# GpSimd makes the low part of every third weight tile in the four feed-forwards

## The chip, the cores and the metric

The kernel runs on one core of one Trainium2 chip. The time is the device time of one execution in microseconds (us); the time before is the median of three runs. The profile is one profiled execution. Five engines work beside each other: TensorE (PE, with its weight loads shown apart as PEld), VectorE (DVE), ScalarE (ACT), GpSimd (POOL) and SyncE (SP), which here only issues the loads of the weights.

## The reference: what is computed

A sequence of 256 positions of width 1024 passes through two blocks, all in float32. The first block has two layers, each with a feed-forward, a mixer (an RWKV time mix in layer 0, a differential attention in layer 1) and a second feed-forward. The second block has two attentions with gates and a sparse expert layer over 128 x 128 experts (PEER). The change touches the four feed-forwards of the first block:

```python
D_MODEL = 1024; SEQ = 256; D_FF = 2816
def swiglu(h, w_in, w_out):
    gate, up = jnp.split(h @ w_in, 2, axis=-1)
    return (jax.nn.silu(gate) * up) @ w_out

x = x + 0.5 * swiglu(rms_norm(x, ffn_norm[l, 0]), ffn_w_in[l, 0], ffn_w_out[l, 0])   # ffn00, ffn10
...
x = x + 0.5 * swiglu(rms_norm(x, ffn_norm[l, 1]), ffn_w_in[l, 1], ffn_w_out[l, 1])   # ffn01, ffn11
```

## The kernel before, in words

All weights are cut into tiles of 128 partitions x 1024 float32 (512 KB each), numbered 0, 1, 2, ... over the whole program in the order of their use (table `STAGES`). Each tile is multiplied in two parts: a high part (the value rounded to the type fp32r, tile `tile_high`) and a low part (what the rounding left, `tile_low`). A tile n goes through a pipeline:

- SP loads it into raw slot n mod 4 (`load_tile`, line 158), after the low part of tile n-4 has been made, since that reads the slot.
- ACT makes the high part in slot n mod 3 (`split_high`, line 173), after TensorE has used tile n-3.
- The low part is raw minus high, in slot n mod 3: on DVE (`split_low`, line 185), or on POOL (`split_low_on_pool`, line 197) where `on_pool(n)` holds. In the kernel before that is every n divisible by 3 from the second block on.
- TensorE waits for the low part (`take`) and multiplies.

The order on each engine is that of the code: every engine has one program (`vector_program`, `pool_program`, ...) that calls one function per stage. In those, calls of `split_low(k, upto)` say up to which tile DVE makes low parts before it goes on; a tile that is POOL's is skipped there. POOL's counter is its own: `split_low_on_pool(k, upto)` makes all of POOL's tiles that are due up to `upto`, one after the other.

A feed-forward has 66 tiles: for each of 22 groups f of 128 hidden features a gate tile, an up tile and a down tile. They are used in the order gate 0, up 0, gate 1, up 1, down 0, gate 2, up 2, down 1, ..., down 20, down 21. `tensor_ffn` multiplies gate and up tiles with both parts of the activations `hT` side by side (lines 275, 276 and 279) and the down tiles with `ffn_hidden_high` and `ffn_hidden_low` (lines 235 to 237). For each f ACT takes half of the gate sum and of the up sum out of PSUM (lines 472, 476), makes silu (479) and the rounded hidden values (484). DVE adds the halves (498, 502: one input in PSUM), multiplies them (506) and makes `ffn_hidden_low` (510), the last two with both inputs in SBUF. `split_low` calls stand between them.

Each feed-forward starts with a norm (`vector_norm`, `pool_norm`, `scalar_norm`, `tensor_norm`): ACT sums the squares of two halves of x, DVE makes a mean (354), POOL its inverse root (384, twice), DVE and ACT scale (356, 340), DVE then runs `split_low(k, base + 3)`, which makes those low parts of the first three tiles that are still missing, TensorE turns x (316), and DVE with ACT makes the four pieces of `hT` in both parts (370 from PSUM, 345 on ACT, 364 with both inputs in SBUF). TensorE can't start before the last 364.

The first tiles of the four feed-forwards are 0 (ffn00), 98 (ffn01), 180 (ffn10) and 262 (ffn11), so with every third n the tiles of POOL would be: gate 0 and then the up tiles in ffn00, up 0 and then the down tiles in ffn01, gate 0 and the up tiles in ffn10, the gate tiles from gate 1 on in ffn11.

Of the kernel before, what the change touches and what calls it, by code (L numbers as in the profile page):

```python
# [54 lines left out]
def offsets(table):  # L55
    out, at = {}, 0
    for name, n in table:
        out[name] = (at, at + n)
        at += n
    return out, at  # L60


FIRST, N_TILES = offsets(STAGES)
COL_AT, N_COLS = offsets(COLS)
CONST_AT, N_CONSTS = offsets(CONSTS)
POOL_FROM, POOL_SHARE = FIRST["in_q_a"][0], 3


def on_pool(n):

    return n >= POOL_FROM and n % POOL_SHARE == 0


def ffn_tile(f, what):
# [86 lines left out]
def low_made(k, n):  # L161
    return (k.pool_low_made if on_pool(n) else k.tile_low_made).at(n)
# [15 lines left out]
def split_low(k, upto):  # L178

    vector = k.vector  # L180
    while k.low_at < min(upto, N_TILES):
        n = k.low_at
        if not on_pool(n):
            vector.wait_ge(*k.tile_high_made.at(n))
            vector.tensor_tensor(k.low[:, n % SLOTS, :], k.raw[:, n % RAW_SLOTS, :],  # L185
                                 k.high[:, n % SLOTS, :].bitcast(F32), ALU.subtract).then_inc(*k.tile_low_made.mark(n))
        k.low_at += 1


def split_low_on_pool(k, upto):  # L190

    pool = k.pool
    while k.pool_low_at < min(upto, N_TILES):
        n = k.pool_low_at
        if on_pool(n):
            pool.wait_ge(*k.tile_high_made.at(n))
            pool.tensor_tensor(k.low[:, n % SLOTS, :], k.raw[:, n % RAW_SLOTS, :],  # L197
                               k.high[:, n % SLOTS, :].bitcast(F32), ALU.subtract).then_inc(*k.pool_low_made.mark(n))
        k.pool_low_at += 1
# [179 lines left out]
def pool_norm(k, s):  # L379
    pool = k.pool  # L380
    for tb in range(TB):
        ss = k.small[:, tb:tb + 1]
        pool.wait_ge(*k.mean_made.at((s, tb)))
        pool.tensor_tensor(ss, ss, k.minus_half[:, 0:1], ALU.pow).then_inc(*k.root_made.mark((s, tb)))  # L384
# [181 lines left out]
def rows_of(quarter, n=1):  # L566
    return slice(quarter * SMALL, (quarter + n) * SMALL)
# [819 lines left out]
def pool_rwkv(k):  # L1387
    pool, r = k.pool, k.room["rwkv"]
    pool_norm(k, "rwkv")

    pool.wait_ge(*k.lora_used.at("g2"))
    pool.wait_ge(*k.decays.at("sums"))
    for quarter in range(1, QUARTERS):
        pool.wait_ge(*k.constant_made.now())
        pool.memset(r["TIT"][rows_of(quarter), :, 0:quarter * SMALL], 0.0).then_inc(*k.constant_made.mark("TIT_zero"))
    pool.wait_ge(*k.constant_made.now())
    inverse = r["u"](11)[:, D:2 * D]
    pool.memset(inverse, 0.0).then_inc(*k.constant_made.mark())
    pool.wait_ge(*k.constant_made.now())
    pool.memset(inverse[:, 0:SMALL * SMALL:SMALL + 1], 1.0).then_inc(*k.constant_made.mark("unit"))  # L1400
    pool.wait_ge(*k.scaled.at("k'"))
    pool.wait_ge(*k.mix_low_made.at((2, 1)))
    pool.wait_ge(*k.features_out.at(("w_r", 3)))
    pool.tensor_tensor(r["rk"], r["rT"], r["kT"], ALU.mult).then_inc(*k.rk_made.mark("rk"))
    pool.wait_ge(*k.scaled.at("k"))
    pool.wait_ge(*k.rk_made.at("rk"))
    pool.memset(r["TI"][rows_of(0), :, SMALL:2 * SMALL], 0.0).then_inc(*k.constant_made.mark("TI_zero"))
    pool.wait_ge(*k.small_turned.at("TIT"))
    pool.wait_ge(*k.constant_made.now())
    for quarter in (2, 3, 0, 1):  # L1410
        rows = rows_of(quarter)
        pool.tensor_copy(r["TIT"][rows, :, rows], r["turned"][rows, :, :].rearrange("p i q -> p q i")).then_inc(
            *k.small_copied.mark("TIT"))
        pool.wait_ge(*k.small_copied.now())
    pool_factors(k, 0)
    for half in range(2):
        pool_head_root(k, 0, half)
    pool_factors(k, 1)
    for half in range(2):
        pool_head_root(k, 1, half)  # L1420


def pool_head_root(k, tb, half):
    var = head_stats(k.room["rwkv"], half)[1]
    k.pool.wait_ge(*k.y_normed.at(("var", tb, half)))
    k.pool.tensor_tensor(var, var, k.minus_half[:, 0:8], ALU.pow).then_inc(*k.y_root.mark((tb, half)))


def pool_factors(k, tb):

    pool, r, done = k.pool, k.room["rwkv"], k.factors_made
    g_of, y2 = r["g_tok"][:, tb, :], r["y2"]
    pool.wait_ge(*k.loaded["ln"].at("ln"))
    pool.wait_ge(*k.scaled.at("bonus"))
    pool.wait_ge(*k.v_out.at(("w_v", tb, 1)))
    if tb:
        pool.wait_ge(*k.y_made.at((0, 1)))
    else:
        pool.wait_ge(*k.per_head_done.at(("w", 0, 1)))
    pool.tensor_tensor(by_head(y2), by_head(r["v_tok"][:, tb, :]), spread(r["bonus"][:, tb * HEADS:(tb + 1) * HEADS], HD),  # L1440
                       ALU.mult).then_inc(*done.mark())
    pool.wait_ge(*done.now())
    pool.tensor_tensor(y2, y2, r["ln"][:, D:2 * D], ALU.add).then_inc(*done.mark())
    pool.wait_ge(*done.now())
    pool.tensor_tensor(y2, y2, g_of, ALU.mult).then_inc(*done.mark())
    pool.wait_ge(*done.now())
    pool.tensor_tensor(g_of, g_of, r["ln"][:, 0:D], ALU.mult).then_inc(*done.mark(tb))
# [15 lines left out]
def pool_root(k, ss, heads, made, key, done):  # L1463
    k.pool.wait_ge(*made.at(key))
    k.pool.tensor_tensor(ss, ss, k.minus_half[:, 0:heads], ALU.pow).then_inc(*done.mark(key))  # L1465
# [77 lines left out]
def pool_kv(k):  # L1543
    r = k.room["kv"]
    pool_norm(k, "kv")
    for g in range(2):
        for tb in range(TB):
            pool_root(k, r["ss"](tb, g), 8, k.keys_summed, (tb, g), k.keys_root)
# [257 lines left out]
def pool_diff(k):  # L1806
    r = k.room["diff"]
    pool_norm(k, "diff")
    for g in range(2):
        for tb in range(TB):  # L1810
            pool_root(k, r["ss"](tb, g), 8, k.keys_summed, ("q", tb, g), k.keys_root)
    for half in range(2):
        for tb in range(TB):
            pool_root(k, r["out_ss"](tb, half), 4, k.out_summed, (tb, half), k.out_root)
# [430 lines left out]
def pool_mix2(k):  # L2245
    r = k.room["mix2"]
    first = FIRST["in_q_a"][0]
    pool_norm(k, "mix2")
    split_low_on_pool(k, first + 3 + SLOTS)
    for tb in range(TB):  # L2250
        pool_root(k, r["ss"](tb), 8, k.qa_summed, tb, k.qa_root)
    split_low_on_pool(k, first + 5 + SLOTS)
    for tb in range(TB):
        pool_root(k, r["key_ss"](tb), 2, k.qa_summed, ("k", tb), k.qa_root)
    split_low_on_pool(k, FIRST["peer_q"][0])
# [410 lines left out]
def pool_peer(k):  # L2666
    pool_norm(k, "peer")
    split_low_on_pool(k, N_TILES)
# [47 lines left out]
def pool_program(k):  # L2716
    k.pool.wait_ge(*k.constant_made.at("minus_half"))
    k.pool.wait_ge(*k.loaded["ident"].at("ident"))
    pool_norm(k, "ffn00")
    pool_rwkv(k)  # L2720
    pool_norm(k, "ffn01")
    pool_kv(k)
    pool_norm(k, "ffn10")
    pool_diff(k)
    pool_norm(k, "ffn11")
    pool_mix2(k)
    pool_peer(k)

# [55 lines left out]
def program(nc, A, out, stack, tables):  # L2784
# [163 lines left out]
    scalar_program(k)  # L2948
    vector_program(k)
    pool_program(k)  # L2950


# [104 lines left out]
```

## Time and profile before

| | |
|---|---|
| time, median of 3 runs | 2407.72 us (2406.58 to 2408.39) |
| the profiled execution's own time | 2408.31 us |
| its span, first to last instruction | 2406.7 us |
| PE / PEld busy | 2237.6 / 1944.5 us |
| DVE busy | 1599.6 us |
| ACT busy | 1099.7 us |
| POOL busy | 353.9 us |

Busy times of different engines lie beside each other. The profile has a page (busy times, slices of the span, the chain of work that ended last, costliest groups) and answers about its trace: a timeline (start, duration, engine, line, what is written and read, and in brackets how long the engine had been idle and who ended that), sums over windows, and lists of who waited for whom. Times in it count from the start of the span. In the timeline an engine's instructions overlap a little at their ends: the next one starts up to 0.1 us before the last one's shown end.

```profile
PE   7997979889998999779999878999999999999999
DVE  5667693566666666856665765798557668988454
POOL 0000102200000000100003112222222222222232
```

Each digit is the busy share of one of 40 slices in tenths. POOL is all but idle in the first half, in which the feed-forwards lie (about 17 to 204, 507 to 694, 760 to 947 and 1071 to 1258 us).

### The profile page before, as it was taken

The numbers are of one execution on the slowest core, as the hardware profiler recorded it, in microseconds if no ns is written. First come the engines' busy times: TensorE is split into PE (matmuls) and PEld (weight loads), VectorE is DVE, ScalarE is ACT, GpSimd is POOL, SyncE is SP. The second block draws the span as 40 slices with busy tenths as digits, with TensorE's granted clock in tenths as the row PEclk, the third lists the DMA queues.
The fourth block names the chain that finished last, engine by engine and source line by source line (L and its number), as shares of the span: only waits on it lengthen the run. The fifth ranks groups of instructions, "written<-read, shape, count | busy, mean of one in ns | idle before, by whom it ended". The sixth has DMA issues, their size and how long they took to land.

```text
span 2406.7 us, 34988 instructions
## 1 busy us (share of the span) xinstructions
PE 2237.6 (93%) x14026; PEld 1944.5 (81%) x14026; DVE 1599.6 (66%) x2643; ACT 1099.7 (46%) x1619; POOL 353.9 (15%) x168
## 2 busy tenths in 40 slices
PE   7997979889998999779999878999999999999999
PEld 6887769878877887568878667998999997887887
DVE  5667693566666666856665765798557668988454
ACT  5554532155554555545554764444433333333443
POOL 0000102200000000100003112222222222222232
PEclk9998995799999999779999888999999999999999
DMA  5665130056644664226655224444444443443554
GB/s 188 191 191 169 54 132 10 1 150 191 188 154 150 186 190 163 70 79 193 188 189 176 88 70 155 171 160 157 166 159 149 141 150 132 146 152 115 197 189 156
DMA packets 96655, 352.12 MB, mean 146 GB/s; under 512 B 10880, under 2 KB 11776, under 8 KB 96048
## 3 DMA queue, kind: packets, MB, share of 16 engines
q1 hardware_dynamic: 96496, 349.90, 44.4%
q8 instruction: 112, 1.84, 0.3%
q14 instruction: 47, 0.39, 0.0%
HBM read 348.81 MB, written 1.05 MB: 145 GB/s over the span
## 4 chain that ended last, share of the span: by engine, by line
PE 79%; DVE 15%; ACT 3%; issue 2%; POOL 1%; DMA 0%; SPq 0%; ACTq 0%; DVEq 0%
PE psum L235 16%; PE psum L237 15%; PE psum L236 15%; PE psum L276 14%; PE psum L275 6%; PE psum L2353 4%; DVE tile_low L185 3%; PE psum L864 2%; PE psum L316 1%; ACT tile_high L173 1%; PE psum L279 1%; POOL small L1465 1%; DVE hT L364 1%; DVE peer_active L2551 1%; PE psum L630 1%
## 5 line engine op out<-in xcount | busy, mean ns | idle before, releaser
L185 DVE TENSOR_TENSOR tile_low<-raw_tiles,tile_high 128x1024 fp32r<-128x1024 f32 x543 | 676.9, 1249 | 437.9 <-ACT tile_high L173 435.7
L173 ACT ACTIVATE tile_high<-raw_tiles 128x1024 fp32r<-128x1024 f32 x650 | 686.0, 1056 | 572.2 <-PE psum L237 572.1
L276 PE MATMUL psum<-hT,tile_high 128*128 128x512 f32 x1408 | 497.3, 397 | 11.0 <-DVE hT L364 11.0
L197 POOL TENSOR_TENSOR tile_low<-raw_tiles,tile_high 128x1024 fp32r<-128x1024 f32 x107 | 269.4, 2518 | 838.8 <-ACT tile_high L173 838.8
L235 PE MATMUL psum<-hT,tile_high 128*128 128x256 f32 x1280 | 372.8, 291 | 11.7 <-DVE tile_low L185 6.4
L236 PE MATMUL psum<-hT,tile_high 128*128 128x256 f32 x1280 | 365.7, 286 | 0.0
L237 PE MATMUL psum<-hT,tile_low 128*128 128x256 f32 x1280 | 365.4, 285 | 0.0
L235 PE MATMUL psum<-tile_high,hT 128*128 128x512 f32 (+1 forms) x848 | 344.7, 407 | 17.3 <-DVE mix_arena L2190 8.8
L275 PE MATMUL psum<-hT,tile_low 128*128 128x256 f32 x1232 | 345.9, 281 | 0.0
L237 PE MATMUL psum<-tile_high,hT 128*128 128x512 f32 (+1 forms) x848 | 334.5, 394 | 0.0
L236 PE MATMUL psum<-tile_low,hT 128*128 128x512 f32 (+1 forms) x848 | 333.9, 394 | 0.0
L276 PEld LDWEIGHTS psum<-hT,tile_high 128*128 128x128 f32 x1408 | 260.7, 190 | 62.5 <-DVE ffn_norm L370 12.3
L235 PEld LDWEIGHTS psum<-hT,tile_high 128*128 128x128 f32 x1280 | 250.4, 196 | 14.3 <-issue 13.0
L236 PEld LDWEIGHTS psum<-hT,tile_high 128*128 128x128 f32 x1280 | 249.4, 195 | 0.0
L237 PEld LDWEIGHTS psum<-hT,tile_low 128*128 128x128 f32 x1280 | 248.9, 194 | 0.0
L275 PEld LDWEIGHTS psum<-hT,tile_low 128*128 128x128 f32 x1232 | 234.9, 191 | 8.4
L235 PEld LDWEIGHTS psum<-tile_high,hT 128*128 128x128 f32 x848 | 164.1, 194 | 56.2 <-issue 12.5
L237 PEld LDWEIGHTS psum<-tile_high,hT 128*128 128x128 f32 x848 | 162.3, 191 | 35.6
L236 PEld LDWEIGHTS psum<-tile_low,hT 128*128 128x128 f32 x848 | 163.3, 193 | 31.2
L384 POOL TENSOR_TENSOR small<-small,minus_half 128x1 f32<-128x1 f32 x18 | 13.8, 765 | 877.0 <-DVE small L354 877.0
L235 PE MATMUL psum<-tile_high,ffn_hidden_high 128*128 128x512 f32 x352 | 139.3, 396 | 2.5 <-DVE ffn_hidden_low L510 2.5
L236 PE MATMUL psum<-tile_low,ffn_hidden_high 128*128 128x512 f32 x352 | 139.0, 395 | 0.0
(343 smaller groups left out, 2894.2 us busy)
## 6 DMA issues: line engine op xcount, KB each, us to landing
raw_tiles<-ffn_in_dram SPq DMA_DIRECT2D x176, 512.0 KB, 3.7
raw_tiles<-peer_u_dram SPq DMA_DIRECT2D x128, 512.0 KB, 3.5
raw_tiles<-peer_v_dram SPq DMA_DIRECT2D x128, 512.0 KB, 3.5
raw_tiles<-ffn_out_dram SPq DMA_DIRECT2D x88, 512.0 KB, 3.5
raw_tiles<-w_kv_dram SPq DMA_DIRECT2D x16, 512.0 KB, 3.5
raw_tiles<-in_gates_dram SPq DMA_DIRECT2D x16, 512.0 KB, 3.4
raw_tiles<-peer_q_dram SPq DMA_DIRECT2D x16, 512.0 KB, 4.2
raw_tiles<-w_k_dram SPq DMA_DIRECT2D x8, 512.0 KB, 3.6
```

The lines of the kernel that those rows point to most:

```text
L173: scalar.activation(k.high[:, n % SLOTS, :], k.raw[:, n % RAW_SLOTS, :], ACT.Copy).then_inc(*k.tile_high_made.mark(n))
L185: vector.tensor_tensor(k.low[:, n % SLOTS, :], k.raw[:, n % RAW_SLOTS, :], k.high[:, n % SLOTS, :].bitcast(F32), ALU.subtract).then_inc(*k ...
L197: pool.tensor_tensor(k.low[:, n % SLOTS, :], k.raw[:, n % RAW_SLOTS, :], k.high[:, n % SLOTS, :].bitcast(F32), ALU.subtract).then_inc(*k.p ...
L235: k.tensor.matmul(out, still[0], moving[0], start=first, stop=False)
L236: k.tensor.matmul(out, still[0], moving[1], start=False, stop=False)
L237: return k.tensor.matmul(out, still[1], moving[0], start=False, stop=last)
L275: k.tensor.matmul(ps[:, 0:T], low[:, c, :], both[:, c, 0, :], start=False, stop=False, skip_group_check=True)
L276: ins = k.tensor.matmul(ps, high[:, c, :], both[:, c, :, :], start=(c == 0), stop=(c == KC - 1), skip_group_check=True)
L279: k.tensor.matmul(ps[:, 0:T], low[:, c, :], both[:, c, 0, :], start=False, stop=False, skip_group_check=True)
L316: ins = k.tensor.transpose(ps[:, c * P:(c + 1) * P], src[:, c * P:(c + 1) * P], k.ident)
L864: ins = tensor.matmul(ps[:, i * HD:(i + 1) * HD], lhs, rhs, start=(j == 0), stop=(j == len(todo) - 1))
L2353: ins = tensor.matmul(ps[:, :, n], r["i_hot"](q)[:, :, n], r["j_gates"](q)[:, w, :, n], start=(w == 0), stop=(w == PARTS - 1))
```

## The change

`on_pool` now also holds for every third tile of the four feed-forwards, and POOL's program gets a call of `split_low_on_pool` behind each feed-forward's norm. 88 low parts, 22 in each feed-forward, move from DVE to POOL. SP and TensorE wait for them on POOL's semaphore. Nothing else in the programs changes; all lines below line 71 move down by one.

```diff
@@ on_pool
-    return n >= POOL_FROM and n % POOL_SHARE == 0
+    fed = any(FIRST[s][0] <= n < FIRST[s][1] for s in ("ffn00", "ffn01", "ffn10", "ffn11"))
+    return (fed or n >= POOL_FROM) and n % POOL_SHARE == 0
@@ pool_program
     pool_norm(k, "ffn00")
+    split_low_on_pool(k, FIRST["ffn00"][1])
     pool_rwkv(k)
     pool_norm(k, "ffn01")
+    split_low_on_pool(k, FIRST["ffn01"][1])
     pool_kv(k)
     pool_norm(k, "ffn10")
+    split_low_on_pool(k, FIRST["ffn10"][1])
     pool_diff(k)
     pool_norm(k, "ffn11")
+    split_low_on_pool(k, FIRST["ffn11"][1])
     pool_mix2(k)
```

POOL's order from the start to the first work of the RWKV stage, before:

```order
L384 ISA
L384 TENSOR_TENSOR small<-small,minus_half 128x1 x4
L1395 MEMSET rwkv_arena 32x32x32
L1395 MEMSET rwkv_arena 32x32x64
L1395 MEMSET rwkv_arena 32x32x96
L1398 MEMSET rwkv_arena 128x1024
```

and now:

```order
L385 ISA
L385 TENSOR_TENSOR small<-small,minus_half 128x1 x2
L198 TENSOR_TENSOR tile_low<-raw_tiles,tile_high 128x1024 x22
L385 TENSOR_TENSOR small<-small,minus_half 128x1 x2
L1396 MEMSET rwkv_arena 32x32x32
L1396 MEMSET rwkv_arena 32x32x64
```

The 22 low parts of ffn00, the first of them tile 0's, stand behind the two roots of its norm and ahead of those of the RWKV norm.

DVE's order in the norm of ffn00 and its first group, before:

```order
L354 TENSOR_SCALAR small<-small 128x1 x2
L356 TENSOR_SCALAR ffn00_norm<-x,small 128x1024
L185 TENSOR_TENSOR tile_low<-raw_tiles,tile_high 128x1024 x3
L370 TENSOR_TENSOR ffn00_norm<-psum,cols 128x4x128 x2
L364 TENSOR_TENSOR hT<-ffn00_norm,hT 128x4x128
```

and now:

```order
L355 TENSOR_SCALAR small<-small 128x1 x2
L357 TENSOR_SCALAR ffn00_norm<-x,small 128x1024
L186 TENSOR_TENSOR tile_low<-raw_tiles,tile_high 128x1024 x2
L371 TENSOR_TENSOR ffn00_norm<-psum,cols 128x4x128 x2
L365 TENSOR_TENSOR hT<-ffn00_norm,hT 128x4x128
```

DVE makes two of the first three low parts (tiles 1 and 2) where it made three.

DVE's order from the stage w_kv into the norm of ffn10, before:

```order
L185 TENSOR_TENSOR tile_low<-raw_tiles,tile_high 128x1024 x3
L1525 TENSOR_SCALAR kv_shared<-psum,cols 128x4x128 x2
L354 TENSOR_SCALAR small<-small 128x1 x2
L356 TENSOR_SCALAR ffn10_norm<-x,small 128x1024
L185 TENSOR_TENSOR tile_low<-raw_tiles,tile_high 128x1024 x2
L370 TENSOR_TENSOR ffn10_norm<-psum,cols 128x4x128 x2
L364 TENSOR_TENSOR hT<-ffn10_norm,hT 128x4x128
```

and now:

```order
L186 TENSOR_TENSOR tile_low<-raw_tiles,tile_high 128x1024 x2
L1526 TENSOR_SCALAR kv_shared<-psum,cols 128x4x128 x2
L355 TENSOR_SCALAR small<-small 128x1 x2
L357 TENSOR_SCALAR ffn10_norm<-x,small 128x1024
L186 TENSOR_TENSOR tile_low<-raw_tiles,tile_high 128x1024 x2
L371 TENSOR_TENSOR ffn10_norm<-psum,cols 128x4x128 x2
L365 TENSOR_TENSOR hT<-ffn10_norm,hT 128x4x128
```

The low part that has gone is the last of the three ahead of line 1525, tile 180's; the two inside the norm (tiles 181 and 182) stay where they were, and tile 180's comes on POOL behind the norm's second root, at the same time as they do.

## Rows read from the trace of the kernel before

**Rows 1.** Windows: start:end, length, busy of PE PEld DVE ACT POOL, clock, DMA
```profile
30.00:200.00 170.00, 170.00 (x894) 144.70 (x893) 108.20 (x144) 88.73 (x144) 0.00 (x0) 1.00 0.62 192
```
**Rows 2.** Waits of PE in ffn01, 507 to 696 us: total, times, longest
```profile
PE psum L276 <- DVE hT L364: 2.3, 1, 2.3
PE psum L235 <- DVE ffn_hidden_low L510: 0.6, 1, 0.6
```
**Rows 3.** Timeline within ffn00: start, us, engine, line, what, times, idle before
```profile
61.58 1.05 ACT L173 ACTIVATE tile_high<-raw_tiles 128x1024 fp32r<-128x1024 f32 x1
...
64.61 1.05 ACT L173 ACTIVATE tile_high<-raw_tiles 128x1024 fp32r<-128x1024 f32 x1
...
66.83 0.42 DVE L510 TENSOR_TENSOR ffn_hidden_low<-ffn_act,ffn_hidden_high 128x256 fp32r<-128x256 f32 x1
...
66.86 0.27 PE L279 MATMUL psum<-hT,tile_low 128*128 128x256 f32 x1
...
69.64 0.28 PE L279 MATMUL psum<-hT,tile_low 128*128 128x256 f32 x1
```
**Rows 4.** The tile tile_low, POOL's part: duration ns min/median/max, first and last start
```profile
L197 POOL TENSOR_TENSOR tile_low<-raw_tiles,tile_high x107: 2351/2418/3702, 1263.1 to 2391.7; 128x1024 fp32r<-128x1024 f32 x107
```
**Rows 5.** Timeline, DVE and POOL in the norm of the PEER stage
```profile
1486.62 1.23 DVE L185 TENSOR_TENSOR tile_low<-raw_tiles,tile_high 128x1024 fp32r<-128x1024 f32 x1
...
1489.16 1.47 DVE L364 TENSOR_TENSOR hT<-peer_active,hT 128x512 fp32r<-128x512 f32 x1
...
1486.88 3.20 POOL L197 TENSOR_TENSOR tile_low<-raw_tiles,tile_high 128x1024 fp32r<-128x1024 f32 x1
```
**Rows 6.** Timeline, DVE and POOL inside the PEER stage
```profile
1692.27 1.23 DVE L2551 TENSOR_TENSOR peer_active<-peer_active,peer_iota 128x1024 f32<-128x1024 f32 x1
1693.41 3.40 DVE L185 TENSOR_TENSOR tile_low<-raw_tiles,tile_high 128x1024 fp32r<-128x1024 f32 x1
...
1692.81 2.92 POOL L197 TENSOR_TENSOR tile_low<-raw_tiles,tile_high 128x1024 fp32r<-128x1024 f32 x1 [5.71 <-ACT tile_high L173]
```
**Rows 7.** Timeline, norm of ffn00, ACT, DVE and POOL
```profile
8.46 2.93 ACT L173 ACTIVATE tile_high<-raw_tiles 128x1024 fp32r<-128x1024 f32 x3
...
9.53 3.50 DVE L185 TENSOR_TENSOR tile_low<-raw_tiles,tile_high 128x1024 fp32r<-128x1024 f32 x3
12.94 1.28 DVE L370 TENSOR_TENSOR ffn_norm<-psum,cols 128x512 f32<-128x512 f32 x2
...
8.81 0.99 POOL L384 TENSOR_TENSOR small<-small,minus_half 128x1 f32<-128x1 f32 x1 [0.30 <-DVE small L354]
```
**Rows 8.** Timeline, norm of ffn01 and its first group; the last row from the chain
```profile
501.85 1.23 DVE L185 TENSOR_TENSOR tile_low<-raw_tiles,tile_high 128x1024 fp32r<-128x1024 f32 x1
...
504.98 0.68 DVE L370 TENSOR_TENSOR ffn_norm<-psum,cols 128x512 f32<-128x512 f32 x1
...
517.03 1.05 ACT L173 ACTIVATE tile_high<-raw_tiles 128x1024 fp32r<-128x1024 f32 x1
...
520.56 0.23 PE psum L235
```
**Rows 9.** Timeline, norm of ffn10, DVE and POOL
```profile
752.93 2.35 DVE L185 TENSOR_TENSOR tile_low<-raw_tiles,tile_high 128x1024 fp32r<-128x1024 f32 x2
755.20 1.28 DVE L370 TENSOR_TENSOR ffn_norm<-psum,cols 128x512 f32<-128x512 f32 x2
...
752.43 0.99 POOL L384 TENSOR_TENSOR small<-small,minus_half 128x1 f32<-128x1 f32 x1 [0.49 <-DVE small L354]
```
**Rows 10.** Timeline, norm of ffn11, DVE and POOL
```profile
1068.32 0.68 DVE L364 TENSOR_TENSOR hT<-ffn_norm,hT 128x512 fp32r<-128x512 f32 x1
...
1065.07 0.99 POOL L384 TENSOR_TENSOR small<-small,minus_half 128x1 f32<-128x1 f32 x1 [0.49 <-DVE small L354]
```
**Rows 11.** Windows behind the norms of ffn01 and ffn10, columns as Rows 1
```profile
509.00:512.00 3.00, 3.00 (x11) 2.51 (x10) 0.00 (x0) 0.07 (x1) 0.00 (x0) 0.50 0.00 0
760.00:765.00 5.00, 5.00 (x16) 4.32 (x17) 0.47 (x1) 0.00 (x0) 0.00 (x0) 0.50 0.01 3
```

## The prediction

> **What bounds the kernel now.** I began with the busy times (table of the profile): PE 2237.6 of 2406.7 us, DVE 1599.6, ACT 1099.7, POOL 353.9. DVE is the second busiest, so relieving it looks useful; whether it is depends on who waits for whom. The sums over windows come next: in a stretch of 170 us inside ffn00 PE is busy for 170.00 us, at full clock, DVE for 108.2 [rows 1]. So in a feed-forward's steady part nothing can be gained by a freer DVE. Third, the list of PE's waits in ffn01 has two lines, each one wait: 2.3 us at the start, for the last piece of `hT`, and 0.6 us at the end, for the last `ffn_hidden_low` [rows 2]. The other three feed-forwards have the same two. The question is thus what the change does (a) to the slack of the steady part and (b) to the four norms, where DVE's work is on the path that sets the end.
>
> **The steady part: covered, 0 us.** DVE loses 88 low parts; nothing waits for the time that frees. POOL gains 88 at 2.42 us, with ends 2.35 and 3.70 [rows 4]. One group of three tiles takes PE 8.4 us, one POOL tile per group fills 2.4 of them. The tightest is an up tile (ffn00, ffn10): ACT's high part starts at 64.61 and is out at 65.66, and POOL ends near 68.1; PE comes to that tile at 69.6 [rows 3], slack 1.5 us, of which PE's earlier weight load takes some 0.2. A gate tile (ffn11): high part out at 62.63, POOL's low at 65.1, PE there at 66.6 to 66.9 [rows 3], slack 1.5. A down tile follows the same way. The load of tile n+4 is issued 1.2 us later than before, behind POOL's tile; it is wanted by ACT a good 9 us after issue and lands 3.7 us after it (page, DMA issues), so SP's queue takes it. Upper end: if every POOL tile took its 3.70, the slack would be 65.66 + 3.70 = 69.4, just met.
>
> **POOL and DVE keep each other out.** This is the price in the norms. In the PEER norm POOL begins a low part at 1486.88, while DVE makes one (until 1487.85): POOL's takes 3.20 instead of 2.4 and ends at 1490.08. DVE's line 364 starts at 1489.16 and ends at 1490.63, 0.55 after POOL, lasting 1.47 [rows 5] where it lasts 0.68 undisturbed [rows 10]. And inside PEER, POOL begins at 1692.81, in the middle of DVE's instruction of 1692.27; it ends at 1695.73, and DVE's next (1693.41, 3.40 us) ends 1.08 behind it [rows 6]. So an instruction of DVE with both inputs in SBUF runs either before or after POOL's, and POOL, once waiting, goes in between two of DVE's. The Trainium skill says it as a rule (page "SBUF — State Buffer", section "Who interferes with whom"): the port pair that GpSimd and VectorE share is an exclusive lock, not shared bandwidth. It speaks against this change; the rows agree. What it leaves open is who gets the pair when both wait; if DVE did, the ffn10 term below would be 0.8 and the sum about 3.3.
>
> In the steady part this only moves covered work: `ffn_hidden_low` (line 510, 66.83 before [rows 3]) ends some 0.3 behind POOL, at 68.4; PE wants it a tile (2.8) after 69.6, at 72.4.
>
> **ffn00: +1.3.** Before, DVE makes three low parts from 9.53 and turns to line 370 at 12.94 [rows 7]. ACT has the high parts of tiles 0 to 2 out at about 9.5, 10.5 and 11.4 (three in 2.93 us from 8.46) [rows 7]. POOL's second root ends at 9.80 [rows 7], so POOL starts tile 0 then and holds until 12.17; DVE's tile 1, ready at 10.5, ends 1.08 later at about 13.2, tile 2 after 1.14 more, and line 370 starts near 14.27. 14.27 - 12.94 = 1.33. Lower end: without the holding DVE would be through with tile 2 at 12.6, a gain of 0.3.
>
> **ffn01: +0.8 and +0.3.** Tile 99 is POOL's. The order is that of the PEER norm: second root, POOL asks while DVE makes its one low part (501.85 [rows 8], against 1486.62 [rows 5]). POOL then ends 1490.08 - 1486.62 = 3.46 after that start, at 505.31, line 364 at 505.86, and the next line 370 would start 0.08 before, at 505.78 instead of 504.98 [rows 8]: 0.80. Then the first group: ACT makes the high part of tile 102, the first down tile, only at 517.03 to 518.08, behind a table load; POOL has the low at 520.48, and line 510, kept out meanwhile, ends 0.28 later at 520.76 (+0.14 to PE), where PE came to that tile at 520.56 [rows 8]: 0.34. Ends 0 and 1.1 for the two, if nothing or all is paid.
>
> **ffn10: +2.2.** DVE makes tiles 181 and 182 from 752.93 and reaches line 370 at 755.20. POOL's root ends at 753.42 [rows 9], in the middle of tile 181's low part. As in rows 6, POOL goes in between: DVE's second starts at 754.07, lasts 3.40, and line 370 comes at 754.07 + 3.33 = 757.40. 757.40 - 755.20 = 2.20. The other end is DVE first: POOL from 755.2 to 757.5, line 364 kept out, +0.8. I take 2.2, since POOL asks in the middle of DVE's instruction, as in rows 6.
>
> **ffn11: 0.** Tile 264 is POOL's, from 1066.05 (root 1065.07 + 0.99) to 1068.4. DVE's own low part of it falls away, but line 370 waits for PE's turned x anyway; line 364, at 1068.32 [rows 10], is kept out for 0.1 us at most.
>
> **Feed-forward ends: 0.** The 0.6 [rows 2] hangs on ACT's high part and DVE's low part of the next stage's first tile, and on line 510. None moves.
>
> **TensorE's clock: +0.5.** Behind the norms PE runs at 0.50 of its clock (1.2 GHz): through 509 to 512 in ffn01, 760 to 765 in ffn10 [rows 11]. A longer idle stretch ahead can lengthen such a stretch; from 3 to 5 us at half speed costs 1.0. I take half of one such step, ends -0.7 and +2. The Trainium skill (page "TensorE: Matmul & The Clock Gate", Part 1) says that how many matmuls run slow at a start varies from run to run, which would make this term scatter; no run here shows two executions.
>
> Sum: 1.33 + 0.80 + 0.34 + 2.20 + 0 + 0.5 = 5.2 us. On the profiled execution's own 2408.3 us (span 2406.7 and 1.6 around it) that is 2413.5; that execution lies 0.6 above the median of the runs, 2407.7, so I predict 2412.9.
>
> **Rivals.**
> 1. DVE keeps its turn (its own instructions first, POOL's behind). ffn10 costs 0.8 instead of 2.2, the rest as above: +3.8 with the clock, 2411.5. For it: no row shows the contest in a norm with two low parts. Against: rows 6.
> 2. The steady part has less slack than I read: POOL's tile is kept waiting by DVE (up to 1.3 us, the 3.70 of rows 4) and comes later than 69.6 for PE. If each of the 88 tiles cost PE 0.2 us, that is 17.6 us on top: about 2430. It decides from a stretch of more than 1.3 us. Against: in the group the POOL tile starts when DVE idles or reads PSUM.
> 3. The other side: the norms gain. DVE has one low part less ahead of line 370 in ffn00, and the POOL tile falls where DVE works from PSUM or waits. Place: the norm of ffn00, price at most 12.6 - 12.94 = -0.3, the other norms 0, so 2407.4: not slower. It decides if DVE's tile 1 isn't held beyond 10.7. Against: POOL starts 0.7 us before that tile's high part is out. A gain of over 4.8 us has no place at all: the four end waits together are 4 x 0.6 = 2.4.
>
> **Chances and range.** Forecast 0.60, rival 1 0.17, rival 2 0.08, rival 3 0.12, and 0.03 for what I haven't seen. About 0.2% (4.8 us, to 2412.5) is what a measurement of this kernel can tell from no change, and my forecast lies right above it: of its 0.60 I give 0.40 to slower and 0.20 to within. Rival 1 gives 0.14 within, 0.03 slower; rival 2 all slower; rival 3 0.10 within, 0.02 faster; the rest 0.01 each. Slower 0.52, within 0.45, faster 0.03. The range runs from 2407.8, which leaves out rival 3 and a little more, to 2417.5 (all upper ends: 5.2 + 1.5 of clock + 0.3, and room for a small part of rival 2).
>
> **What the changed profile would show.** In the norms: POOL's low part from 9.8 and DVE's first low part lasting 2.7 us in ffn00; a 1.47 us line 364 in ffn01; a 3.40 us low part in ffn10; PE's waits for `hT` longer by those sums. In the steady part: PE busy throughout, no wait for POOL, line 510 lasting up to 2.8 us in ffn00 and ffn10. I am wrong if PE waits for POOL's `tile_low` in every group (then rival 2), or if the starts of PE behind the norms don't move (then rival 3).

## The result, and the profile after

The changed kernel takes 2412.0 us (median of 31 runs), the kernel before 2406.6 us in as many runs beside it. The ratio is 1.0021, 95% interval 1.0016 to 1.0027: slower by 5.1 us (3.9 to 6.5). The prediction was 2412.9 us and 5.2 us slower; that its time is 0.9 us too high is due to its base, the median of three runs (2407.7), which 31 runs put at 2406.6. The profiled execution took 2413.6 us with a span of 2411.9, against 2408.3 and 2406.7 before.

The first part of the page of the changed kernel, and the two groups of low parts (out<-in, count | busy, mean ns of one | idle before):

```profile
PE 2238.7 (93%) x14026; PEld 1945.4 (81%) x14026; DVE 1580.2 (66%) x2555; ACT 1101.1 (46%) x1619; POOL 567.0 (24%) x256
...
L186 DVE TENSOR_TENSOR tile_low<-raw_tiles,tile_high 128x1024 fp32r<-128x1024 f32 x455 | 572.5, 1260 | 363.9 <-ACT tile_high L174 362.1
L198 POOL TENSOR_TENSOR tile_low<-raw_tiles,tile_high 128x1024 fp32r<-128x1024 f32 x195 | 482.5, 2475 | 1368.4 <-ACT tile_high L174 1368.4
```

88 low parts have left DVE, over 104 us of its work (676.9 to 572.5 us), and yet DVE's busy time fell by 19 us alone. Nearly all of the rest is line 511, the old 510, which makes `ffn_hidden_low` and is busy for 82 us more. The costliest groups of DVE from 20 to 1262 us, in the changed kernel:

```profile
L186 DVE TENSOR_TENSOR tile_low<-raw_tiles,tile_high 128x1024 fp32r<-128x1024 f32 x240 | 299.0, 1248 | 108.6 <-ACT tile_high L174 107.3
L511 DVE TENSOR_TENSOR ffn_hidden_low<-ffn_act,ffn_hidden_high 128x256 fp32r<-128x256 f32 x88 | 119.2, 1354 | 27.4 <-ACT ffn_hidden_high L485 27.4
```

The kernel before had 37.0 us, 420 ns each, for the same 88 instructions. Nothing in them changed: they stand on the engine while POOL works, and the trace counts that as busy. In ffn00 and in ffn10 20 of the 22 are held so, to 2.3 or 2.4 us each, in ffn01 one, in ffn11 none.

PE's waits, by who ended them, in the stretches of ffn00, ffn01, ffn10 and ffn11 (total, times, longest; the answers to [rows 2]):

```profile
PE psum L277 <- DVE hT L365: 4.4, 1, 4.4
PE psum L236 <- DVE ffn_hidden_low L511: 0.6, 1, 0.6
...
PE psum L277 <- DVE hT L365: 3.1, 1, 3.1
PE psum L236 <- DVE ffn_hidden_low L511: 1.0, 2, 0.6
...
PE psum L277 <- DVE hT L365: 5.3, 1, 5.3
...
PE psum L277 <- DVE hT L365: 2.5, 1, 2.5
```

The waits for `hT` were 3.1, 2.3, 3.2 and 2.4 us. They grew by 1.3, 0.8, 2.1 and 0.1; ffn01 has a second wait, of 0.4. That is 4.7 us of the 5.2 by which the span grew.

DVE and POOL in the norms of ffn00, ffn01 and ffn10 in the timeline (start, us, engine, line; they answer [rows 7, 8, 9]):

```profile
10.36 3.88 DVE L186 TENSOR_TENSOR tile_low<-raw_tiles,tile_high 128x1024 fp32r<-128x1024 f32 x2 [1.08 <-ACT tile_high L174]
14.15 1.28 DVE L371 TENSOR_TENSOR ffn_norm<-psum,cols 128x512 f32<-128x512 f32 x2
...
9.65 2.36 POOL L198 TENSOR_TENSOR tile_low<-raw_tiles,tile_high 128x1024 fp32r<-128x1024 f32 x1
...
503.54 1.23 DVE L186 TENSOR_TENSOR tile_low<-raw_tiles,tile_high 128x1024 fp32r<-128x1024 f32 x1
...
506.07 1.48 DVE L365 TENSOR_TENSOR hT<-ffn_norm,hT 128x512 fp32r<-128x512 f32 x1
...
503.79 3.20 POOL L198 TENSOR_TENSOR tile_low<-raw_tiles,tile_high 128x1024 fp32r<-128x1024 f32 x1
...
756.50 4.52 DVE L186 TENSOR_TENSOR tile_low<-raw_tiles,tile_high 128x1024 fp32r<-128x1024 f32 x2
760.95 1.28 DVE L371 TENSOR_TENSOR ffn_norm<-psum,cols 128x512 f32<-128x512 f32 x2
...
756.97 2.97 POOL L198 TENSOR_TENSOR tile_low<-raw_tiles,tile_high 128x1024 fp32r<-128x1024 f32 x1
```

In ffn00 DVE's two low parts take 3.88 us, more than the three before did (3.50). In ffn01 line 365 takes 1.48 in place of 0.69. In ffn10 the same two low parts take 4.52 in place of 2.35: POOL's went in between them.

The steady part, the same stretch as [rows 1] and a group as in [rows 3]:

```profile
30.00:200.00 170.00, 170.00 (x897) 144.82 (x896) 124.07 (x125) 88.75 (x145) 48.19 (x20) 1.00 0.62 190
...
67.45 2.43 DVE L511 TENSOR_TENSOR ffn_hidden_low<-ffn_act,ffn_hidden_high 128x256 fp32r<-128x256 f32 x1 [0.67 <-ACT ffn_hidden_high L485]
...
67.19 2.41 POOL L198 TENSOR_TENSOR tile_low<-raw_tiles,tile_high 128x1024 fp32r<-128x1024 f32 x1 [5.95 <-ACT tile_high L174]
```

PE is busy for all 170 us as before. In ffn00 DVE is now busier (124.07 against 108.20 us) with 19 instructions fewer.

### The profile page after: what moved, and what is told of

Same layout as the page of the kernel before. It is cut to its first block, busy times and chain, and to the rows that moved or that the text cites. A ratio compares the mean times of both kernels' runs of the same rounds, so it can differ in the third digit from the quotient of the medians.

```text
span 2411.9 us, 34988 instructions
## 1 busy us (share of the span) xinstructions
PE 2238.7 (93%) x14026; PEld 1945.4 (81%) x14026; DVE 1580.2 (66%) x2555; ACT 1101.1 (46%) x1619; POOL 567.0 (24%) x256
## 4 chain that ended last, share of the span: by engine, by line
PE 79%; DVE 15%; ACT 4%; issue 2%; POOL 1%; DMA 0%; SPq 0%; ACTq 0%; DVEq 0%
PE psum L236 16%; PE psum L238 15%; PE psum L237 15%; PE psum L277 14%; PE psum L276 6%; PE psum L2354 4%; DVE tile_low L186 4%; PE psum L865 2%; PE psum L317 1%; ACT tile_high L174 1%; PE psum L280 1%; POOL small L1466 1%; DVE hT L365 1%; DVE peer_active L2552 1%; PE psum L631 1%
## 5 line engine op out<-in xcount | busy, mean ns | idle before, releaser
L186 DVE TENSOR_TENSOR tile_low<-raw_tiles,tile_high 128x1024 fp32r<-128x1024 f32 x455 | 572.5, 1260 | 363.9 <-ACT tile_high L174 362.1
L198 POOL TENSOR_TENSOR tile_low<-raw_tiles,tile_high 128x1024 fp32r<-128x1024 f32 x195 | 482.5, 2475 | 1368.4 <-ACT tile_high L174 1368.4
L238 PE MATMUL psum<-tile_high,ffn_hidden_low 128*128 128x512 f32 x352 | 139.0, 395 | 0.0
```

Of the source, the lines that this page charges most:

```text
L238: return k.tensor.matmul(out, still[1], moving[0], start=False, stop=last)
```

## The experiments

Ratios are against the kernel before, timed beside each. All diffs but those of e5, e7, e8 and e9 are against the changed kernel.

**e1: only the four tiles that fall into norms.**

```diff
-    fed = any(FIRST[s][0] <= n < FIRST[s][1] for s in ("ffn00", "ffn01", "ffn10", "ffn11"))
+    fed = n in (0, 99, 180, 264)
```

> Only the four tiles of the change that POOL makes inside a norm are moved (0, 99, 180, 264); the other 84 stay on DVE. Theory (POOL and DVE keep each other out in the norms, and that is all the change costs): nearly the whole loss, +4.3 us (1.3 + 0.8 + 2.2 + 0), and PE's waits for hT as in the changed kernel: 4.4, 3.1, 5.3 and 2.5 us. Rival (the loss comes from the 84 tiles of the steady part): +0 to +0.5 us and waits of 3.1, 2.3, 3.2, 2.4 as before.

Measured: 1.0018 (1.0008 to 1.0027), +4.3 us (1.9 to 6.5). PE's waits for `hT` in the four feed-forwards:

```profile
PE psum L277 <- DVE hT L365: 4.4, 1, 4.4
...
PE psum L277 <- DVE hT L365: 3.1, 1, 3.1
...
PE psum L277 <- DVE hT L365: 5.4, 1, 5.4
...
PE psum L277 <- DVE hT L365: 2.2, 1, 2.2
```

The waits grow by 1.3, 0.8, 2.2 and -0.2 us, 4.1 in all. Four instructions out of 88 carry nearly the whole loss.

**e2: the other 84.**

```diff
-    fed = any(FIRST[s][0] <= n < FIRST[s][1] for s in ("ffn00", "ffn01", "ffn10", "ffn11"))
+    fed = any(FIRST[s][0] + SLOTS <= n < FIRST[s][1] for s in ("ffn00", "ffn01", "ffn10", "ffn11"))
```

> The other 84 tiles on POOL, the first three tiles of each feed-forward on DVE as before. Theory: PE's waits behind the norms are those of before (3.1, 2.3, 3.2, 2.4), the wait at ffn01's first down tile (0.3 to 0.4 us) stays, time +0.3 us, within 1 of no change. Rival (steady part costs): +4 us or more.

Measured: 0.9992 (0.9983 to 1.0001). The waits for `hT` are 3.1, 2.3, 3.2 and 2.3, and ffn01's line is `ffn_hidden_low`: 1.0 in two waits, the 0.4 us at the first down tile among them. No loss, as the theory says. The -1.9 us isn't clear of noise: the interval runs from -4.1 to +0.2 us. In e2's profiled execution the part up to the end of ffn11 is 0.4 us shorter than before and the part behind it, which the change doesn't touch, 4.0 us (last section).

**e3: the same work on POOL, but earlier.** Tiles 99 and 180 alone are POOL's, and made ahead of the roots.

```diff
-    fed = any(FIRST[s][0] <= n < FIRST[s][1] for s in ("ffn00", "ffn01", "ffn10", "ffn11"))
+    fed = n in (99, 180)
...
+    split_low_on_pool(k, FIRST["ffn01"][0] + 2)
     pool_norm(k, "ffn01")
...
+    split_low_on_pool(k, FIRST["ffn10"][0] + 1)
     pool_norm(k, "ffn10")
```

> Tiles 99 and 180 on POOL, but ahead of the two roots of their norms, when their high parts are ready and DVE makes no low part; tiles 0 and 264 and all others of the feed-forwards on DVE. Theory (the coincidence costs, not POOL's speed or the later loads): 0 us, waits for hT 2.3 (ffn01) and 3.2 (ffn10) as before, in place of the 3.1 and 5.3 of the changed kernel. Rival (POOL's longer instruction or the load held back by it costs): +3 us, the waits as in the changed kernel.

Measured: 1.0002 (0.9993 to 1.0011); waits for `hT` 2.3 and 3.2. POOL and DVE around the norm of ffn10:

```profile
743.93 2.40 POOL L198 TENSOR_TENSOR tile_low<-raw_tiles,tile_high 128x1024 fp32r<-128x1024 f32 x1 [12.55 <-ACT tile_high L174]
...
752.09 2.35 DVE L186 TENSOR_TENSOR tile_low<-raw_tiles,tile_high 128x1024 fp32r<-128x1024 f32 x2
```

POOL is as slow as ever, only at 743.93, when DVE has nothing to do. The 2.1 us of ffn10 are gone. It is the meeting that costs, not POOL's duration. The loads held back by these two tiles go out earlier here too, so e3 by itself doesn't part the meeting from a late load. The changed kernel's trace does: there PE's added wait in these norms is for `hT`, behind the lengthened instructions of DVE, and not for a weight tile.

**e9: other work on POOL in the norms**, in the kernel before.

```diff
     pool_norm(k, "ffn01")
+    for i in range(3):
+        ...
+        k.pool.memset(k.apart, 0.0).then_inc(*k.apart_made.mark())
     pool_norm(k, "ffn10")
+        ... (the same three memsets)
     pool_norm(k, "ffn11")
+        k.pool.tensor_copy(k.apart[:, 384:768], k.apart[:, 0:384]).then_inc(*k.apart_made.mark())
+        ... (three times, as above)
```

> The kernel before, with other work on POOL behind the roots: three memsets of 128x768 in ffn01 and in ffn10, three copies of 128x384 SBUF to SBUF in ffn11; their results are not used. Theory A (any POOL instruction keeps DVE's two-input instructions out): DVE's low part or line 364 that falls on a memset lasts up to 0.7 us longer. Theory B (only a POOL instruction that reads SBUF does): beside the memsets DVE's times stay 1.23 and 0.68, and only the copies of ffn11 lengthen an instruction of DVE.

The timeline in the norms of ffn10 and ffn11:

```profile
753.14 2.35 DVE L185 TENSOR_TENSOR tile_low<-raw_tiles,tile_high 128x1024 fp32r<-128x1024 f32 x2
...
753.59 2.33 POOL L2730 MEMSET apart<- 128x768 f32 x3
...
1068.60 0.72 DVE L364 TENSOR_TENSOR hT<-ffn_norm,hT 128x512 fp32r<-128x512 f32 x1
...
1066.30 2.48 POOL L2735 COPY apart<-apart 128x384 f32<-128x384 f32 x3
```

Timed in one execution (2402.4 us). Three memsets lie right across DVE's two low parts, and these take 2.35 us as in [rows 9]. So POOL's being busy is not what holds DVE; theory A falls. The copies met line 364 only at their end (0.72 against 0.68 us), and otherwise a low part that had begun before them (1066.06, 1.23 us) and may have kept them out: too little to show that a read is what does it, so that half of B stays open.

**e4: how much slack the steady part has.** All 252 tiles from each feed-forward's fourth on go to POOL (`return fed or (n >= POOL_FROM and n % POOL_SHARE == 0)`, with `fed` as in e2).

> All tiles of the feed-forwards from the fourth on are POOL's (252 in place of 88), the first three DVE's. POOL is then busy 7.3 of the 8.4 us of a group. Theory (each low part has 1.3 us of slack or more, and line 510 another 3.7): the steady part still shows PE busy throughout, no wait for POOL beyond the first groups, time within 3 us of before. Rival (the 88 tiles were already near the edge; line 510, kept out by POOL's back-to-back instructions, becomes late): PE waits in every group, 0.3 us or more in each, +26 us or more.

Measured in one execution: 2409.3 us, against 2406.6 for the median of the runs before and 2408.3 for the profiled one. A window over ffn01, and POOL within ffn00:

```profile
510.00:690.00 180.00, 179.57 (x941) 152.81 (x941) 80.40 (x86) 93.44 (x151) 154.34 (x63) 0.99 0.60 180
...
66.81 4.95 POOL L198 TENSOR_TENSOR tile_low<-raw_tiles,tile_high 128x1024 fp32r<-128x1024 f32 x2 [0.62 <-ACT tile_high L174]
```

POOL is busy for 154 of 180 us, and PE still for 179.6. The only new waits are 0.4 us at the first down tile, in three of the four feed-forwards. So the steady part was further from the edge than the prediction's 1.5 us of slack made it look: that slack is met anew by each tile, and three tiles of 2.41 us still fit into a group of 8.4.

**e5, e6: DVE's low parts behind the last piece of `hT`**, in the kernel before and in the changed one.

```diff
@@ vector_norm
         *k.scaled_by_vector.mark((s, 0)))
-    split_low(k, ahead)
+    if s == "ffn00":
+        split_low(k, 1)
...
     if parts:
         low(*pieces[-1])
+    split_low(k, ahead)
```

> The kernel before, with DVE's low parts of the norms (all nine norms) moved behind the last piece of hT; in ffn00 tile 0's stays ahead. If DVE's place in the norm's path is what counts: a gain, 1.3 us in ffn00, 0.5 in ffn01, 1.5 in ffn10, 0 in ffn11 (there PE's turning sets the pace), and some 2 us in the other five norms: -5 us. Rival (the tiles are wanted as soon as hT is there, or the loads behind them come late): 0 or slower, with PE waits for tile_low behind the norms.

> The changed kernel with the same shift of DVE's low parts. POOL's low part in the norm then meets only one piece of DVE's work, line 364. Theory: the change's loss shrinks from 5 us to about 1.2 (0.4 in ffn01, 0.4 in ffn10, 0.3 at ffn01's first down tile), so e5 plus 1.2: -3.8 us against the kernel before. Rival (POOL's instruction costs its length wherever it stands): e5 plus 4 to 5 us, 0 against before.

Measured: e5 0.9980 (0.9971 to 0.9989), -4.8 us; e6 0.9988 (0.9979 to 0.9997), -2.9 us. PE's first product in ffn00 comes at 16.29 us in e5, at 17.57 before: 1.3 us earlier, as reckoned. The waits for `hT` at the start of the four feed-forwards are 1.8, 1.8, 1.8 and 2.4 us in e5, 3.1 us less in all, also as reckoned. The 2 us reckoned for the other five norms don't show in the trace: PE's waits for `hT` behind them (line 235) go from 3.7 to 3.3 us. So 3.5 of the 4.8 us have a place in the waits; the interval (2.7 to 7.0) allows that they are all. The rival falls: no wait for a low part is new behind a norm. The norm of ffn10 in e6:

```profile
758.18 1.15 DVE L366 TENSOR_TENSOR hT<-ffn_norm,hT 128x512 fp32r<-128x512 f32 x1
...
756.41 2.36 POOL L198 TENSOR_TENSOR tile_low<-raw_tiles,tile_high 128x1024 fp32r<-128x1024 f32 x1
```

With no low part of DVE's there, POOL's starts at once, and only one piece of `hT` meets its end: 1.15 in place of 0.69 us. The change then costs 1.9 us by the difference of the two ratios, each uncertain by 2 us either way, where it cost 5.1. PE's waits say it more sharply: 1.8, 2.2, 2.2 and 2.4 us for `hT` and 0.4 at ffn01's first down tile, 1.2 us more than in e5, as expected.

**e7: the order at the end of each feed-forward**, in the kernel before.

```diff
@@ scalar_ffn (vector_ffn with split_low likewise)
-        split_high(k, up + SLOTS + 1)
+        if f < FC - 1:
+            split_high(k, up + SLOTS + 1)
```

> The kernel before, but in the last group of each feed-forward ACT makes the rounded hidden values, and DVE ffn_hidden_low, ahead of the parts of the next stage's first tile. If the 0.6 us wait at each end hangs on that order: the four waits go, -2.4 us. If it hangs on silu and the sums ahead of it: the waits stay.

Measured: 0.9981 (0.9971 to 0.9991), -4.6 us. The four waits of [rows 2], second line, are gone. From PE's first product to the first update of x ffn01 takes 185.8 us where it took 186.6, and ffn11 gains the same 0.8; but ffn10 gains 0.5 and ffn00 0.1. That is 2.1 us in all in this execution, near the expected 2.4, which lies just inside the interval of the measured 4.6 (2.2 to 7.0).

**e8, e10: both shifts, without and with POOL's share of the steady part** (for e10 `fed` as in e2).

> The kernel before with both shifts: DVE's low parts behind the norm's last piece of hT, and the last group's hidden values ahead of the next stage's parts. If the two gains lie in different places, they add: -4.8 (measured for the first alone) and -2.4 to -4.5 (reckoned, and measured, for the second), 7 to 9 us faster than before, waits for hT about 2.4 us each or less and none at the ends. If they are the same slack, no more than 5.

> The same, with every third tile of the feed-forwards from the fourth on made by POOL (84 tiles, none in a norm). Theory (nothing waits for DVE in the steady part, POOL's share neither costs nor gains there): the time of e8 plus 0.3 us for ffn01's first down tile. Rival (a freer DVE does help somewhere, as the -1.9 us of e2 might be read): 2 us faster than e8.

Measured: e8 0.9961 (0.9948 to 0.9973), 2398.4 us; e10 0.9955 (0.9941 to 0.9969), 2395.7 us. The gains of e5 and e7 add. In e8 the waits for `hT` at the four starts are 1.8, 2.1, 2.2 and 2.4 us, and those at the ends are gone; together that is 4.9 us, and in what the rest of the gain consists isn't shown. To tell e8 from e10 both were timed again:

> e8 once more, beside e10, since their intervals overlap by far. Expected of e8: 0.996 of before, as in the first timing.

> Theory (POOL's 84 tiles of the steady part neither cost nor gain): within 1 us of e8. Rival (they gain, as e2's -1.9 us and the first timing's -1.4 us might be read): 2 us faster than e8.

Measured: 0.9968 (0.9956 to 0.9980), 2398.5 us, and 0.9954 (0.9941 to 0.9968), 2396.0 us. Both beat both kernels. Over the 11 runs of each, e10's mean is 1.9 us below e8's with a standard error of 1.1. That the share gains 2 us is likelier than not, and isn't shown; where it would gain stays open. The traces warn against reading it into the steady part: in e10's first profiled execution ffn01 and ffn10 took 185.0 and 184.3 us, with PE at full clock from their first product on, in e8's 185.8 and 185.9 with 3.4 us at half clock in each, and in e10's second 187.6 and 185.8.

## Why the prediction was right

- **Steady part, 0 us.** Right: PE is busy throughout, and e2 shows no loss for 84 of the 88 tiles. `ffn_hidden_low` is held as foreseen (2.43 us, ending 0.3 behind POOL), and covered.
- **POOL and DVE keep each other out.** Right, and it is the carrier of the result: e1 has the loss with four tiles, e3 has none with two of the same tiles at another time. The Trainium skill (page "SBUF — State Buffer", section "Who interferes with whom") names the exclusive lock. A sentence of the same page (section "SBUF: two separate sides") restricts it, against DVE instructions with two SBUF inputs, to GpSimd work that reads SBUF. e9's memsets, which read nothing and held nothing up, agree with that.
- **ffn00, 1.3 us.** The wait grew by 1.3; DVE came to its next step at 14.15, forecast 14.27, the root being 0.11 us early in this execution.
- **ffn01, 0.8 and 0.3.** Measured 0.8 and 0.4. Reading the term from the PEER norm, where before had the same order [rows 5], gave POOL's 3.20 us and line 365's 1.48 us nearly to the digit.
- **ffn10, 2.2.** Measured 2.1. This was the term with the far ends, 0.8 and 2.2. Rival 1 (DVE keeps its turn) falls: POOL took 2.97 us from 756.97, so it ended at 759.94, and DVE's second low part behind it, at 761.02. The rule by which the term was chosen, that POOL once waiting goes in between two of DVE's instructions, is not general. The 3.70 us of [rows 4] is a case against it in the trace of before:

```profile
1585.22 1.43 DVE L2530 TENSOR_TENSOR peer_active<-peer_active 128x256 f32<-128x256 f32 x4
...
1585.22 3.70 POOL L197 TENSOR_TENSOR tile_low<-raw_tiles,tile_high 128x1024 fp32r<-128x1024 f32 x1 [7.54 <-ACT tile_high L173]
```

  Four of DVE's instructions, with no semaphore wait between them in the code, end one after the other, and POOL's low part, 1.35 us longer than its 2.35 alone, has waited for all four. DVE's two low parts in the norm of ffn10 each have a semaphore wait ahead of them. Whether that is what lets POOL in was not tested. The prediction took it as left open who goes first. The Trainium skill (page "SBUF — State Buffer", section "Who interferes with whom") does tie it to the order of issue. In ffn10 the trace agrees, since POOL's tile (756.97) was issued ahead of DVE's second low part; at 1585.22 it doesn't, since POOL's came after three of DVE's that started behind it (the last at 1586.23).
- **ffn11, 0, and the ends, 0.** Measured 0.1 and 0.
- **The clock, 0.5.** The size fits by chance rather than by insight. The windows of the changed kernel behind the norms of ffn01 and ffn10 (columns as in [rows 11]):

```profile
510.00:514.00 4.00, 3.91 (x12) 3.43 (x13) 0.69 (x1) 0.01 (x1) 0.00 (x0) 0.50 0.29 118
...
763.50:770.30 6.80, 4.74 (x15) 4.10 (x16) 2.60 (x5) 1.26 (x2) 0.00 (x0) 0.50 0.31 110
```

  The slow stretch after PE's start is longer in ffn01 (4.2 us against 3.4) and shorter in ffn10 (4.7 against 5.2), so the feed-forwards took 1.1 us more, 0.4 of it the new wait, and 0.2 us less. What is left of the 5.2 us beyond the waits, 0.5, is a sum of such parts of both signs, not one cost. The reason that the prediction gave for the term doesn't come out either: PE's wait grew most in ffn10 (3.2 to 5.3 us), and there the slow stretch got shorter.

The forecast stood just above the bound of 4.8 us, and so does the result; its interval (3.9 to 6.5 us) reaches to both sides of the bound, as the near-equal chances of 0.52 and 0.45 said.

## What to carry to other kernels

Before moving work from VectorE to an idle GpSimd, ask not how much time VectorE gets free but which of its two-input instructions on the path will lie beside the moved ones: where nothing waits for VectorE the shift gained nothing that could be shown, and three meetings of 0.8 to 2.1 us in the norms, with one of 0.4 us at ffn01's first down tile, made it a loss. When such an instruction has to go to GpSimd near a critical stretch, place it where VectorE is idle or works from PSUM (in ffn01 two of line 371 took 1.28 us under POOL's tile, as before). Not only two-input instructions are held: in PEER a `CAST` of 128x128 from SBUF (line 2579) took 1.75 us beside a low part of POOL's, 0.23 without one. And read the busy time of an engine with care: 82 of the 104 us that left VectorE's low parts came back as standing time of one unchanged instruction, while a mere reordering in the stretches on the path (e8) was worth 8 to 9 us.

## What had not been expected

Runs of one kernel scatter by more than the effect: the 31 runs before lie between 2400.4 and 2409.2 us. The traces show two places where this arises, both in code that is the same in all kernels. The first is the picking stage of PEER. A window over it, in the kernel before and in e9:

```profile
1640.00:1725.00 85.00, 75.71 (x602) 74.98 (x603) 68.06 (x124) 37.13 (x43) 21.78 (x9) 0.96 0.46 161
```

```profile
1640.00:1725.00 85.00, 79.14 (x634) 78.78 (x635) 66.72 (x125) 38.69 (x46) 24.20 (x9) 0.96 0.52 164
```

In the same 85 us PE gets 32 more products done. Laid over each other from the end of ffn11, the two executions run alike for 370 us, and by 442 us e9 is 4.2 us ahead; e2's is 3.9 ahead. The first 1.2 to 1.6 us of it come with TensorE's clock: when PE starts again after 3 us of standing still, the granted clock stays at 0.50 (1.2 GHz) for 6.8 us in the execution before (from 1642.2), for 3.4 us in e9 and e2. The rest, 2.7 us, comes with two meetings of DVE and POOL. The first of them, before and in e9:

```profile
1684.75 3.43 DVE L2551 TENSOR_TENSOR peer_active<-peer_active,peer_iota 128x1024 f32<-128x1024 f32 x1
...
1684.60 2.51 POOL L197 TENSOR_TENSOR tile_low<-raw_tiles,tile_high 128x1024 fp32r<-128x1024 f32 x1 [8.88 <-ACT tile_high L173]
```

```profile
1687.18 2.10 DVE L185 TENSOR_TENSOR tile_low<-raw_tiles,tile_high 128x1024 fp32r<-128x1024 f32 x1
...
1684.77 3.43 POOL L197 TENSOR_TENSOR tile_low<-raw_tiles,tile_high 128x1024 fp32r<-128x1024 f32 x1 [10.35 <-ACT tile_high L173]
```

Before, POOL comes first and DVE's instruction takes 3.43 us; in e9 POOL waits for one of DVE's, and the one of DVE's that it then holds up takes 2.10. At the next meeting it is 3.40 against 2.05. That the clock's longer stretch tips the order of these meetings fits the times, but no run was made for it. The profiled executions of both kernels have the slow form here, so it takes no part in the 5.2 us between them.

The second place is the stretch from the end of ffn00 to the end of ffn01, with the RWKV stage in it. It takes 490.0 us in the execution before, 492.1 in the changed kernel's, 493.8 in e5's and 486.4 in e8's, and of PE's busy time in it 104, 106, 111 and 96 us lie at half clock. In e5 this hides in the trace what its norms gain. One execution can so be several us off for reasons that have nothing to do with the edit; PE's waits at the edited places and the ratios of many runs are what the accounts above rest on. A shift of a few us in PEER or in the clock may be what sets e2 and e10 a little below their neighbours.
